# Moving transposes, a sample product and their evictions between the first products of an up-projection (one Trainium2 core)

## The edit

Only the order of calls changes, in the programs of ScalarE, VectorE and TensorE. On TensorE the last `h_turn` goes ahead of turns 1 and 2, the sample product ahead of turns 3 to 5, and turns 4 and 5 behind the last `direct`. ScalarE and VectorE follow that order; `round_high(4)` and `round_high(5)` come behind or around `b_part(8)`, and `round_low(4)` and `round_low(5)` behind the low part of `tb`.

```diff
@@ ScalarE
+            high(BLK)
             round_high(1)
             round_high(2)
-            high(BLK)
-            round_high(3)
-            round_high(4)
             sample_out(7, False)
             a_part(7, 1, 64)
+            round_high(3)
+            b_part(8)
+            round_high(4)
             round_high(5)
-            b_part(8)
             act.wait_ge(p_fold, 1)
@@ VectorE
             h_scaled(BLK)
+            low(BLK)
             round_low(1)
             round_low(2)
-            low(BLK)
             dve.wait_ge(p_q, 6)
             dve.wait_ge(a_c11, 1)
             v.tensor_copy(ug[:, 2 + HALF:2 + SEQ], g_bank).then_inc(d_q, 4)
+            low_raw(5, adl[:, 0, :, :], rawp[1][:, 0, :, :], adh[:, 0, :, :])
             round_low(3)
-            round_low(4)
-            low_raw(5, adl[:, 0, :, :], rawp[1][:, 0, :, :], adh[:, 0, :, :])
-            round_low(5)
             dve.wait_ge(p_q, 8)
             dve.wait_ge(a_snap, 1)
             v.tensor_copy(uv[:, 2 + HALF:2 + SEQ], v_bank).then_inc(d_q, 1)
             low_raw(6, tbl[:, :, :, :], tb[:, :, :, :], tbh[:, :, :, :])
+            round_low(4)
+            round_low(5)
             low_raw(7, tcl[:, :, :, :], tc[:, :, :, :], tch[:, :, :, :])
@@ TensorE
             direct(v_bank, 1, 0)
+            h_turn(BLK)
             pe.wait_ge(d_bl, 2 * BLK)
             round_(1)
             round_(2)
-            h_turn(BLK)
             pe.wait_ge(a_c11, 1)
             pe.wait_ge(d_ul, 4)
             direct(g_bank, 0, 1)
-            round_(3)
-            round_(4)
             pe.wait_ge(d_bl, 2 * NBK)
             sample()
-            round_(5)
+            round_(3)
             pe.wait_ge(a_snap, 1)
             direct(v_bank, 1, 1)
+            round_(4)
+            round_(5)
             pe.wait_ge(g_foldm, 1)
             fold()
             pe.wait_ge(d_q, 5)
```

## The computation

```python
x = x + rms_norm(merged @ w_o, g_post_mix)
up, ffn_state = causal_dwconv(rms_norm(x, g_pre_ffn) @ w_up, ffn_prev, w_conv_f, b_conv_f)
gate, val = jnp.split(up, 2, axis=-1)
x = x + rms_norm((jax.nn.gelu(gate) * val) @ w_down, g_post_ffn)
```

## Where the time went without the edit

| what | before |
|---|---|
| time, median of 3 runs | 1729.49 us (1729.4 to 1729.77) |
| profiled execution, its own time | 1729.4 us |
| span of its instructions | 1727.7 us |
| TensorE matmul busy | 1715.5 us (99%) |
| VectorE busy | 1094.1 us (63%) |
| ScalarE busy | 738.7 us (43%) |
| GpSimd busy | 342.8 us (20%) |
| granted TensorE clock, mean | 0.999 |
| chain that ended last | TensorE 97%, VectorE 1%, DMA 1% |

### Profiler output for the unedited kernel

How to read it: one execution, slowest core, us unless ns; L and a number is a source line. 1 busy time by engine, 2 the same in 40 slices (tenths; PEclk the granted TensorE clock), 3 DMA queues, 4 the chain that set the end, 5 groups by cost and what they waited for, 6 DMA issues and landing times.

```text
span 1727.7 us, 27868 instructions
## 1 busy us (share of the span) xinstructions
PE 1715.5 (99%) x9508; PEld 1497.2 (87%) x9508; DVE 1094.1 (63%) x1535; ACT 738.7 (43%) x1302; POOL 342.8 (20%) x271
## 2 busy tenths in 40 slices
PE   9999999999999999999999999999999999999998
PEld 8989998999899889988888888888888888888886
DVE  6365155326523647647688888888887777777566
ACT  6445244334534452235544444444444222223665
POOL 1000000000000000004276666666662011000100
PEclk9999999999999999999999999999999999999999
DMA  5312221231122115443222222222222433432343
GB/s 176 95 54 72 87 71 49 67 104 50 59 82 82 43 60 178 138 159 123 84 65 77 77 77 77 77 77 77 77 84 85 140 126 124 141 99 74 117 133 116
DMA packets 166111, 161.91 MB, mean 94 GB/s; under 512 B 12511, under 2 KB 140859, under 8 KB 166012
## 3 DMA queue, kind: packets, MB, share of 16 engines
q1 hardware_dynamic: 155066, 155.76, 28.1%
q10 hardware_dynamic: 10946, 4.91, 1.0%
HBM read 121.01 MB, written 39.62 MB: 93 GB/s over the span
## 4 chain that ended last, share of the span: by engine, by line
PE 97%; DVE 1%; DMA 1%; ACT 0%; SPq 0%; issue 0%; DVEq 0%; ACTq 0%
PE pair L2860 11%; PE pair L2555 10%; PE pair L2557 9%; PE pair L2556 9%; PE pair L2920 8%; PE pair L2921 8%; PE pair L2922 8%; PE pair L3046 5%; PE pair L3047 5%; PE pair L2509 5%; PE pair L3049 5%; PE pair L2929 2%; PE pair L2731 2%; PE pair L2701 2%; PE pair L2486 2%; PE pair L2484 2%
## 5 line engine op out<-in xcount | busy, mean ns | idle before, releaser
L2555 PE MATMUL pair<-xh,wh 128*128 128x384 f32 (+1 forms) x952 | 329.5, 346 | 0.0
L2557 PE MATMUL pair<-xh,wl 128*128 128x384 f32 (+1 forms) x952 | 311.5, 327 | 0.0
L2556 PE MATMUL pair<-xl,wh 128*128 128x384 f32 (+1 forms) x952 | 310.9, 327 | 0.0
L2555 PEld LDWEIGHTS pair<-xh,wh 128*128 128x128 f32 x952 | 178.9, 188 | 14.2 <-issue 11.5
L2556 PEld LDWEIGHTS pair<-xl,wh 128*128 128x128 f32 x952 | 179.4, 188 | 0.0
L2557 PEld LDWEIGHTS pair<-xh,wl 128*128 128x128 f32 x952 | 178.8, 188 | 0.0
L943 POOL TENSOR_TENSOR srow<-hn,hn 128x512 f32<-128x512 f32 x8 | 12.1, 1508 | 813.5 <-DVE hn L2115 813.2
L3046 PE MATMUL pair<-wh,f 128*128 128x512 f32 x396 | 154.9, 391 | 0.7 <-issue 0.7
L3047 PE MATMUL pair<-wl,f 128*128 128x512 f32 x396 | 154.1, 389 | 0.0
L2278 DVE TENSOR_TENSOR y<-y,pair 128x512 f32<-128x512 f32 x160 | 109.2, 686 | 61.8 <-PE pair L3049 61.7
L3049 PE MATMUL pair<-wh,f 128*128 128x512 f32 x352 | 137.0, 389 | 0.0
(11 more groups left out here) (397 smaller groups left out, 4201.8 us busy)
## 6 DMA issues: line engine op xcount, KB each, us to landing
rawp<-in_w_up SPq DMA_DIRECT2D x88, 256.0 KB, 3.8
raw<-in_w_in SPq DMA_DIRECT2D x80, 256.0 KB, 3.2
f_spill<-cv SPq DMA_DIRECT2D x22, 552.0 KB, 2.8
fraw<-f_spill SPq DMA_DIRECT2D x22, 552.0 KB, 6.0
raw<-in_w_down SPq DMA_DIRECT2D x44, 256.0 KB, 2.8
gat<-gate_spill SPq DMA_DIRECT2D x16, 544.0 KB, 4.5
x_spill<-x SPq DMA_DIRECT2D x16, 512.0 KB, 2.9
gate_spill<-stg SPq DMA_DIRECT2D x32, 192.0 KB, 1.9
```

The lines of the kernel that those rows point to most:

```text
L2555: t_.matmul(b, h, xhi, start=(k == 0), stop=False, skip_group_check=True)
L2556: t_.matmul(b, h, xlo, start=False, stop=False, skip_group_check=True)
L2557: ins = t_.matmul(b, l, xhi, start=False, stop=(k == KD - 1), skip_group_check=True)
```

## Timing with the edit

Run time went up by 0.57%.

The changed kernel takes 1738.81 us (median of 6 runs, 1737.18 to 1740.94) against 1729.45 us before (1729.21 to 1729.83): a ratio of 1.0057, 95% interval 1.0047 to 1.0068. It is slower by 9.4 us. Its profiled execution took 1737.37 us.

A forecast was written before the change was run, and what follows sets the result against it. TensorE, busy for 99% of the span, was taken to bound the stretch, so every gap adds to the time. The terms 1.7 - 0.7 + 4 + 3.6 = 8.6 us gave 1738.0 us, range 1734.0 to 1741.0.

The forecast's parts named there:

- The idle time at the last transposes: On TensorE, turns 1 and 2 no longer fill the wait for hn; the direct product comes some 1.7 us later.
- The wait ahead of product 1 taken away: Ahead of product 1 on TensorE: turns 4 and 5 cover the copy of uv, removing a 0.7 us wait.
- The late sums: GpSimd's sums wait for the last turn, start about 7.1 us later; product 6 follows a gap of about 4 us.
- The backlog on VectorE: Late low part of tb plus 2.5 us of evictions delay u3; product 4 starts about 8.6 us late (term 3.6).
- The other side: If product 6 did not await tb's sums and VectorE's backlog were absorbed: only 1.0 us late, 1730.5 us; no separate chance.

## Review

### Why the prediction was right in direction and size, and where a step missed

The kernel became 9.4 us slower because the change made TensorE, which is busy for 99% of the span, stand idle in four places, and nothing later gave that time back. Two moves carry it. Turns 4 and 5 went behind the last direct product while GpSimd's first weight sums still wait for the last turn; with two row tiles exchanged so that the sums no longer wait for the late turns (the sums freed, below), and all engines in the changed order, the kernel took 1733.7 us instead of 1738.5. And the last transposes of hn (the normalised rows of the last block) went ahead of turns 1 and 2, which had filled the wait for hn; with that part put back it took 1735.2 us. With both it took 1730.1 us against 1729.3 before. The forecast was 1738.0 us (1734.0 to 1741.0); the measured time is 1738.8. Every gap that it named is there, but that the two times lie so close is partly luck: one term was too large, and one loss was left out.

Starts below are taken from one trace before and one after; in the one after, everything came 0.22 us late from ahead of the changed stretch. Products 1, 6, 2, 7, 5, 4 and 3 are those of chunk 2, in the order in which TensorE does them.

**The idle time at the last transposes (forecast 1.7 us late).** VectorE had hn ready at nearly the same moment in either order (855.30 and 855.57 us). In the trace after, TensorE waited 2.37 us for it and then still had 1.97 us of turns to do, so the direct product behind them started 1.98 us late, 0.22 of that from ahead of the stretch. The step held.

**The wait ahead of product 1 taken away (forecast -0.7 us).** The two late turns cover VectorE's copy of the last direct product (uv), and the 0.68 us wait for it is gone. The lag fell from 1.98 to 1.06 us at product 1, by 0.9; the forecast had it there at 1.0.

**The late sums (forecast a gap of 4 us).** The mechanism held: GpSimd started at 873.80 us, near the forecast 873.5, and product 6 waited for the low part of tb, which hangs on these sums. This term was mis-sized. Product 6 started 4.36 us late (880.08 for 875.72), which is 3.3 us more than product 1, not 4. The forecast carried over 4.8 us for the sums up to the end of tb; they took 3.9 (873.80 to 877.68). Before, one of them had run beside VectorE's low part of adh:

```profile
866.83 1.94 DVE L2124 TENSOR_TENSOR adl<-rawp,adh 128x1024 fp32r<-128x1024 f32 x1 [1.48 <-ACT adh L1421]
...
867.77 2.16 POOL L943 TENSOR_TENSOR tb<-rawp,tc 128x512 f32<-128x512 f32 x1
```

After the change VectorE stood idle there, and the same sum took 1.29 us.

**The backlog on VectorE (forecast 3.6 us).** From product 6 to product 4 the lag grew from 4.36 to 7.80 us, by 3.4, and it was 7.97 at product 3. It came as a wait of product 2 for ScalarE's snapshot of product 1 (1.48 us idle) and one of product 4 for u3, a sum on VectorE (1.36 us), in the order in which the forecast put them. Product 4 was forecast 8.6 us late and was 7.8. VectorE's backlog begins behind the low part of tb, and that started 5.8 us late (878.80 for 872.98) and not 6.5, since the sums ended earlier than forecast. With the evictions of turns 4 and 5 moved into the engines' idle time the kernel took 2.2 us less (1736.3), and the first of the two waits was gone. It was gone as well when the sums were freed, where the wait for u3 stayed at 1.5 us: so part of the 3.6 us hangs on the late sums and not on the evictions alone.

**What the forecast left out.** It had no term for TensorE's clock. The gaps cost 7.75 us (the lag of 7.97 less 0.22 from ahead), some 0.85 less than its 8.6; the other trace of the changed kernel, of an execution of 1738.70 us, lost another 1.57 us to the clock. In one trace the 8 narrow and 16 further transposes behind the 2.37 us of idle time took 2.36 us up to the next product at a granted clock of 1.00, in the other 3.93 us, most of it at 0.50, the 1.2 GHz level. The two losses sum to 9.3 us, close to the 9.4 measured. So the median came out right with the gaps too large and the clock missing: two errors of opposite sign. That most executions lose to the clock is inferred from their times: of the nineteen executions of the changed kernel on record two took under 1738 us, both at a mean granted clock of 0.999, and the others, from 1738.4 us up, lie at 0.996 to 0.998. The Trainium skill, "TensorE: Matmul & The Clock Gate", section "What's actually happening", says that a gate sets the clock by how busy the array has recently been, and that the moment at which it goes from slow to fast varies from run to run. These traces agree with the first, and show a like variation of the fall: the same gap of 2.37 us was followed by 0.50 in one and by 1.00 in the other.

**The other side (1.0 us late, 1730.5 us, if the sums were not awaited and the backlog were absorbed).** It did not come about; the waits at product 6 (3.15 us) and product 4 (1.36 us) are in the trace.

Two things stay open. Single executions of the changed kernel took up to 1742.0 us, and of the one with the sums freed up to 1736.6, at mean granted clocks of 0.996 to 0.998; the kernel before had single ones too, up to 1734.1 us at 0.998. No trace of such an execution was taken, so that their excess is the clock as well is likely and not shown. And no run tried to remove the last 1.5 us at product 4.

### What to carry to other kernels

When a call is moved on the engine that sets the time, look for who waits for it on the other engines: here two turns cost nothing where they were put, but a memory reuse made GpSimd wait for the last of them, and a chain of four engines hung on that. Here the transposes that waited for a late operand belonged behind work that needed nothing, not ahead of it: the 1.97 us of turns had been free as filling. A gap of a few microseconds on TensorE can cost more than its length, so compare several executions and read the granted clock behind the gap, since one trace may show only the cheap case.

### What the runs showed of the hardware beyond what was expected

- Behind 2.37 us without a matmul, as eight narrow transposes began, TensorE's granted clock fell to 0.50 for some 3 us in one of two traces of the same kernel, and stayed at 1.00 in the other. The fall cost 1.57 us. With GpSimd's sums freed from the late turns, and with the evictions of these turns moved forward, the gap was the same 2.37 us, and the clock behind it stayed at 1.00 in the trace of each; these two executions took 1.5 and 1.6 us less than the medians of their kernels. Behind the gap of 3.2 us at product 6 the clock fell in two of four traces and cost almost nothing, because the next product waits for a snapshot in any case.
- GpSimd and VectorE slowed each other: GpSimd's sum of two tiles took 2.16 us beside VectorE's subtraction (1.94 us for that one), and 1.29 us and 1.22 us when they ran apart. As far as GpSimd's times, which are rough, show it, the sum that began 0.44 us before the subtraction was not slowed: it took 1.30 us, 0.86 of them beside the subtraction. The Trainium skill, "GPSIMD Engine Reference", section "8. Key points", says that the two share their interfaces to SBUF and contend where VectorE's instruction has two SBUF inputs. This case agrees: that subtraction reads two tiles in SBUF.
